# Cache pages over two DMA queues: GpSimd's queue takes two page units of three, SP's one of three, in place of one of two each

## The chip, the cores and the metric

One Trainium2 chip, one core. The metric is the device time of one execution, in microseconds (us). In the tables TensorE is PE (its weight load PEld), VectorE is DVE, ScalarE is ACT, GpSimd is POOL and SyncE is SP. SPq, ACTq and POOLq are the queues in which these engines issue DMAs.

## What is computed

One step of a decoder with two layers, for 512 prompt tokens and 8 samples with the same weights. Of the three branches of a layer only the sample attention over a paged cache matters here:

```python
ckv_past = cache_ckv[l, page_table].reshape(b_s_dec, past, KV_RANK)     # 8 samples x 32 pages of 128 x 256
kr_past = cache_krope[l, page_table].reshape(b_s_dec, past, ROPE_DIM)   # 32 wide
s_past = (jnp.einsum('bthr,bsr->bhts', q_lat, ckv_past)
          + jnp.einsum('bthd,bsd->bhts', q_rope, kr_past))
...
pr = jax.nn.softmax(sc, axis=-1).astype(ckv_past.dtype)
o_lat = (jnp.einsum('bhts,bsr->bthr', pr[..., :npast], ckv_past)
         + jnp.einsum('bhts,bsr->bthr', pr[..., npast:], ckv_new))
```

Each page is read twice in a layer: transposed, with its rotated part, as keys (144 KB), and plain as values (128 KB). Everything is float32; the page numbers come from `page_table` at run time.

## The kernel before

**Order.** TensorE runs one fixed list of groups (`plan()`): projections, prompt attention, then the key stage, the value stage, the gated linear attention, the output projections and the feed-forward part. The key stage reads 32 key units, the value stage 64 value units; between the units TensorE runs slices of large projections (the fillers `KEY_FILLERS`, then `P1c` and `g1c`). A projection takes its weights from slabs that ACT's queue loads.

**Units.** A key unit `w` is eight pages (four samples, two pages of each), eight DMAs of 144 KB. A value unit `u` is four pages, four DMAs of 128 KB. TensorE reads key units 0 to 31 in order, and then value units 0 to 63: four in a burst, a projection, four in a burst, a projection, and so on.

**Slots.** Keys go into five slots (`KEY_SLOT`; from unit 12 on four slots in turn). Values go into eleven and from unit 33 on nine slots (`VALUE_SLOT`). A unit may be issued once the unit that held its slot has been read: `read K{...}` and `read V{...}` at L2413, L2426, L2495 and L2505; the first value units wait for the last key units or for an earlier group (`SLOT_LEFT`). TensorE waits for `keys w` (L2021) and `values u` (L2052), which its unit's last DMA completes.

**Queues.** Each queue issues in program order, and a wait holds up all that stands behind it. SP's queue takes the even key units and the even value units, GpSimd's the odd ones. Before a unit is issued, `page_numbers` (L667, a register load from `ptab`, shown as L669) reads eight page numbers into registers of the issuing engine. For keys that is once for each unit. For values the eight numbers serve two units, `q` = 0 and 1. SP's queue also carries other transfers at fixed places in its list of keys: `ha_keep`, `wa2`, and behind the unit with i = 5 the store `new_gmlp_v_sample` (L2421). ScalarE waits for that store (`out vs`, L1522) before it rounds the first of the `hb` tiles (L1365).

After its last value unit SP loads `wuvf` and others; GpSimd waits for `pe Us1` and clears the `AT` tiles (L2512).

Of the kernel before, what the change touches and what calls it, by code (L numbers as in the profile page):

```python
# [36 lines left out]
KEY_HOLDER = [max((v for v in range(w) if KEY_SLOT[v] == KEY_SLOT[w]), default=None) for w in range(32)]  # L37
FIRST_SLOTS, LATER_SLOTS = (7, 8, 0, 1, 2, 3, 4, 5, 6, 9, 10), (0, 1, 2, 3, 4, 5, 6, 9, 10)
VALUE_SLOT = [FIRST_SLOTS[u % 11] if u < 33 else LATER_SLOTS[(u - 33) % 9] for u in range(64)]
VALUE_HOLDER = [max((v for v in range(u) if VALUE_SLOT[v] == VALUE_SLOT[u]), default=None) for u in range(64)]  # L40
SLOT_LEFT = {7: "pe mx3", 8: "pe mx3", 0: "read K28", 1: "read K28", 2: "read K29", 3: "read K29",
             4: "read K30", 5: "read K30", 6: "read K31", 9: "read K31", 10: "read K31"}
# [138 lines left out]
class Signals:  # L181
# [30 lines left out]
    def upto(self, event, layer=None):  # L212

        if not self.known:
            return self.sem("pages_loaded"), 16
        layer = self.layer if layer is None else layer
        key, value = self.known[layer, event] if (layer, event) in self.known else self.known[-1, event]
        return self.sem(key), value
# [178 lines left out]
def trunk(nc, a, known):  # L397
# [6 lines left out]
    with stack:  # L404
        S = Signals(nc, stack, known)
        mark, upto, own = S.mark, S.upto, S.own
# [118 lines left out]
        vpg = [sb(f"vpg{i}", [128, 4, KVR]) for i in range(V_SLOTS)]  # L525
# [141 lines left out]
        def page_numbers(engine, u):  # L667

            return nc.values_load_multi_w_load_instructions(  # L669
                ptab[0:1, 8 * u:8 * u + 8], engines=[engine], min_val=0, max_val=pool_pages - 1,  # L670
                skip_runtime_bounds_check_because="the table was clamped to the pool on the chip")[1]
# [1677 lines left out]
        def _(sp):  # L2349
# [13 lines left out]
            for l in range(DEPTH):  # L2363
# [31 lines left out]
                sp.dma_start(fold[:, :, :], a["c_fold"].rearrange("p (a b) -> p a b", a=2)).then_inc(*mark("wuk_loaded", "ld wukT", 16))  # L2395

                sp.wait_ge(*upto("pages clamped"))
                for i in range(16):
                    numbers = page_numbers(mybir.EngineType.SP, 2 * i)
                    w = 2 * i  # L2400
                    if i == 1:
                        sp.wait_ge(*upto("pe q7"))
                        sp.wait_ge(*upto("pe k3"))
                    if i == 2:
                        sp.wait_ge(*upto("free o5"))
                        sp.dma_start(a["ha_keep"][:, 0:3, :], oa[:, 0:3, :]).then_inc(*mark("ha_kept", None, 16))
                        sp.wait_ge(*upto("pe s7b"))
                    if i == 4:
                        sp.wait_ge(*upto("free o7"))
                        sp.dma_start(wa2[:, :], a["w_a2"][bass.ds(l, 1), :, :].rearrange("a r c -> r (a c)")).then_inc(*mark("wa2_loaded", "ld wa2", 16))  # L2410
                        sp.dma_start(a["ha_keep"][:, 3:4, :], oa[:, 3:4, :]).then_inc(*mark("ha_kept", "ha kept", 16))
                    if KEY_HOLDER[w] is not None:
                        sp.wait_ge(*upto(f"read K{KEY_HOLDER[w]}"))  # L2413
                    for q in range(2):
                        for bj in range(4):
                            sp.dma_start(key_page(w, bj, q),
                                         a["cache_keys"][bass.ds(l, 1), bass.ds(numbers[4 * q + bj], 1), :, :].rearrange("a n p c -> p (a n c)")).then_inc(
                                *mark(f"keys_loaded{KEY_SLOT[w]}", f"keys {w}" if q and bj == 3 else None, 16))
                    if i == 5:
                        sp.wait_ge(*upto("vn"))  # L2420
                        sp.dma_start(a["new_gmlp_v_sample"][bass.ds(l, 1), :, :, :].rearrange("a p k b -> p (a k) b"), vf[:, :, TP:T]).then_inc(*mark("vs_stored", "out vs", 16))  # L2421
                for i in range(16):
                    numbers = page_numbers(mybir.EngineType.SP, 2 * i)
                    for q in range(2):
                        u = 4 * i + 2 * q
                        sp.wait_ge(*upto(SLOT_LEFT[VALUE_SLOT[u]] if VALUE_HOLDER[u] is None else f"read V{VALUE_HOLDER[u]}"))  # L2426
                        for bj in range(4):
                            sp.dma_start(vpg[VALUE_SLOT[u]][:, bj, :],
                                         a["cache_vals"][bass.ds(l, 1), bass.ds(numbers[4 * q + bj], 1), :, :].rearrange("a n p r -> p (a n r)")).then_inc(
                                *mark(f"values_loaded{VALUE_SLOT[u]}", f"values {u}" if bj == 3 else None, 16))  # L2430

                sp.dma_start(wuvf[:, :, :], a["w_uv"][bass.ds(l, 1), :, :].rearrange("a (k p) m -> p (a k) m", p=128)).then_inc(*mark("wuvf_loaded", "ld wuvf", 16))
                sp.wait_ge(*upto("pe P17"))
# [25 lines left out]
        @block.gpsimd  # L2459
        def _(pool):  # L2460
            S.enter(-1)
            pool.wait_ge(*upto("pages clamped"))
            for l in range(DEPTH):
                S.enter(l)
                S.last = None
                pool.wait_ge(*upto("pe nq"))
                if l:
                    pool.wait_ge(*upto("pe dn7", l - 1))
                numbers = page_numbers(mybir.EngineType.Pool, 1)
                for p in range(7):  # L2470
                    pool.dma_start(key_page(1, p // 2, p % 2),  # L2471
                                   a["cache_keys"][bass.ds(l, 1), bass.ds(numbers[4 * (p % 2) + p // 2], 1), :, :].rearrange("a n p c -> p (a n c)")).then_inc(
                        *mark("keys_too_loaded3", None, 16))
                pool.wait_ge(*upto("root n1"))
                for k in range(4):
                    pool.wait_ge(*upto(f"free v{k}"))
                    pool.tensor_tensor(vf[:, k, :], vf[:, k, :], rs[:, :], ALU.mult).then_inc(*mark("pool_step"))
                    if k == 0:
                        continue
                    pool.wait_ge(*own())  # L2480
                    pool.tensor_tensor(sq[0][:, :], vf[:, 0, :] if k == 1 else sq[0][:, :], vf[:, k, :], ALU.add).then_inc(*mark("pool_step", "v summed" if k == 3 else None))
                pool.wait_ge(*upto("out kr"))
                pool.wait_ge(*upto("lo krot"))
                pool.wait_ge(*upto("kn"))
                numbers = page_numbers(mybir.EngineType.Pool, 1)
                pool.dma_start(key_page(1, 3, 1),
                               a["cache_keys"][bass.ds(l, 1), bass.ds(numbers[7], 1), :, :].rearrange("a n p c -> p (a n c)")).then_inc(
                    *mark("keys_too_loaded3", "keys 1", 16))
                pool.wait_ge(*upto("pe q7"))
                pool.wait_ge(*upto("pe k3"))  # L2490
                pool.wait_ge(*upto("pe s7b"))
                for w in range(3, 32, 2):
                    numbers = page_numbers(mybir.EngineType.Pool, w)
                    if KEY_HOLDER[w] is not None:
                        pool.wait_ge(*upto(f"read K{KEY_HOLDER[w]}"))  # L2495
                    for q in range(2):
                        for bj in range(4):
                            pool.dma_start(key_page(w, bj, q),  # L2498
                                           a["cache_keys"][bass.ds(l, 1), bass.ds(numbers[4 * q + bj], 1), :, :].rearrange("a n p c -> p (a n c)")).then_inc(
                                *mark(f"keys_too_loaded{KEY_SLOT[w]}", f"keys {w}" if q and bj == 3 else None, 16))  # L2500
                for i in range(16):
                    numbers = page_numbers(mybir.EngineType.Pool, 2 * i + 1)
                    for q in range(2):
                        u = 4 * i + 2 * q + 1
                        pool.wait_ge(*upto(SLOT_LEFT[VALUE_SLOT[u]] if VALUE_HOLDER[u] is None else f"read V{VALUE_HOLDER[u]}"))  # L2505
                        for bj in range(4):
                            pool.dma_start(vpg[VALUE_SLOT[u]][:, bj, :],  # L2507
                                           a["cache_vals"][bass.ds(l, 1), bass.ds(numbers[4 * q + bj], 1), :, :].rearrange("a n p r -> p (a n r)")).then_inc(
                                *mark(f"values_too_loaded{VALUE_SLOT[u]}", f"values {u}" if bj == 3 else None, 16))
                pool.wait_ge(*upto("pe Us1"))  # L2510
                for p in range(2):
                    ins = pool.memset(ATs[p][:, :, :, :], 0.0)  # L2512
                ins.then_inc(*mark("blocks_cleared", "AT empty"))
                pool.wait_ge(*upto("values 63"))

    return S.at

# [39 lines left out]
```

## Time and profile before

| | before |
|---|---|
| three runs | 2096.12, 2097.95 and 2099.93 us; median 2097.95 |
| the profiled execution | 2098.95 us, span 2097.3 us, mean granted clock 0.988 |
| TensorE busy | 2049.4 us (98%) |
| VectorE, ScalarE busy | 1038.1 us (49%), 719.9 us (34%) |
| GpSimd busy | 298.0 us (14%), nearly all of it DMA issues |
| value pages | 256 DMAs on SP's queue, 256 on GpSimd's |
| key pages | 256 on SP's queue, 256 on GpSimd's |

Layer 0 has its key stage from about 195 to 324 us of the span and its value stage from about 336 to 443 us; layer 1 has them from 1233 to 1362 and from 1374 to 1482 us. "Busy" is the share of time in which an engine works on something; a timeline row gives the start, the length from the first to the last of a merged group, the engine, the line, what is written and from what, the count, and in brackets how long the engine had been idle and what ended that. "issue" there is time in which it waited for nothing that the profile shows.

### The profile page before, as it was taken

To read this page: it belongs to the slowest core of one execution; us is meant where nothing else is said; L and a number is where in the kernel's file an instruction comes from. 1 tells how busy PE (TensorE), PEld (TensorE's weight loads), DVE (VectorE), ACT (ScalarE), POOL (GpSimd) and SP (SyncE) were. 2 spreads that over 40 slices of the span, in tenths; PEclk is the share of its full clock that TensorE was granted. 3 is DMA by queue.
4 is the path that set the end of the run, shared out by engine and by line. 5 is a ranking of instruction groups with operands and counts; after the bars stand their busy time and mean duration, and the time that the engine had idled before them with its cause. 6 is when DMAs were issued, how large, how long until landed. Compare 5 with 4: busy or idle time off the path is not lost.

```text
span 2097.3 us, 50031 instructions
## 1 busy us (share of the span) xinstructions
PE 2049.4 (98%) x21100; PEld 1938.8 (92%) x21100; DVE 1038.1 (49%) x1602; ACT 719.9 (34%) x1135; POOL 298.0 (14%) x534
## 2 busy tenths in 40 slices
PE   8999999999999999999999999999999999999998
PEld 8888888889999999999998888888899999999998
DVE  6666523365755444433356654233666554444324
ACT  4444214155333322222234441142653332222221
POOL 0202455510000000000001034556000000000000
PEclk9999999999999999999999999999999999999999
DMA  6315999952332333333343268999424323333232
GB/s 218 125 57 165 305 350 331 345 198 66 117 102 82 100 93 91 100 86 91 96 151 112 84 198 304 359 327 351 129 65 136 97 90 91 93 91 99 84 93 77
DMA packets 165558, 322.45 MB, mean 154 GB/s; under 512 B 24419, under 2 KB 104854, under 8 KB 164822
## 3 DMA queue, kind: packets, MB, share of 16 engines
q10 hardware_dynamic: 46944, 147.87, 23.2%
q1 hardware_dynamic: 93814, 100.04, 14.5%
q0 software_dynamic: 24576, 71.34, 9.7%
q8 instruction: 167, 2.74, 0.5%
q14 instruction: 57, 0.47, 0.1%
HBM read 307.08 MB, written 12.08 MB: 152 GB/s over the span
## 4 chain that ended last, share of the span: by engine, by line
PE 85%; DVE 9%; ACT 2%; issue 1%; DMA 1%; ACTq 0%; SPq 0%; DVEq 0%
PE PS L1778 25%; PE PS L1780 24%; PE PS L1779 24%; PE PS L2025 3%; PE PS L2055 3%; DVE wl L688 2%; PE PS L2030 1%; PE PS L1831 1%; PE PS L1817 1%; ACT P L1448 1%; DVE P L853 1%; DMA vpg<-in_cache_vals 1%; ACT wh L1347 1%; DVE PTl L695 1%; PE PS L2185 0%
## 5 line engine op out<-in xcount | busy, mean ns | idle before, releaser
L1778 PE MATMUL PS<-hh,wh 128*128 128x260 f32 x3008 | 866.9, 288 | 11.4 <-DVE wl L688 8.4
L1780 PE MATMUL PS<-hl,wh 128*128 128x260 f32 x3008 | 854.3, 284 | 0.0
L1779 PE MATMUL PS<-hh,wl 128*128 128x260 f32 x3008 | 853.4, 284 | 0.0
L1778 PEld LDWEIGHTS PS<-hh,wh 128*128 128x128 f32 x3008 | 571.2, 190 | 26.7 <-issue 15.1
L1780 PEld LDWEIGHTS PS<-hl,wh 128*128 128x128 f32 x3008 | 571.5, 190 | 0.0
L1779 PEld LDWEIGHTS PS<-hh,wl 128*128 128x128 f32 x3008 | 570.9, 190 | 0.2
L688 DVE TENSOR_TENSOR wl<-raw,wh 128x1024 fp32r<-128x1024 f32 (+4 forms) x326 | 359.5, 1103 | 321.6 <-ACT wh L1347 321.1
L1347 ACT ACTIVATE wh<-raw 128x1024 fp32r<-128x1024 f32 (+4 forms) x326 | 304.8, 937 | 457.6 <-PE PS L1780 452.0
L1778 PE MATMUL PS<-fh,wh 128*128 128x260 f32 x704 | 199.3, 283 | 0.0
L1780 PE MATMUL PS<-fl,wh 128*128 128x260 f32 x704 | 198.7, 282 | 0.0
L1779 PE MATMUL PS<-fh,wl 128*128 128x260 f32 x704 | 198.6, 282 | 0.0
L2507 POOL DMA_DIRECT2D vpg<-in_cache_vals x256 | 137.4, 537 | 90.5 <-PE PS L2055 60.3
L1779 PEld LDWEIGHTS PS<-fh,wl 128*128 128x128 f32 x704 | 132.6, 188 | 0.1
L1780 PEld LDWEIGHTS PS<-fl,wh 128*128 128x128 f32 x704 | 132.6, 188 | 0.0
L1778 PEld LDWEIGHTS PS<-fh,wh 128*128 128x128 f32 x704 | 132.5, 188 | 0.1
L1511 ACT ACTIVATE gsig<-gsig 128x520 f32<-128x520 f32 x48 | 30.6, 638 | 234.1 <-DVE gsig L990 234.0
L990 DVE TENSOR_TENSOR gsig<-PS,rs 128x520 f32<-128x520 f32 x48 | 33.6, 700 | 142.1 <-PE PS L1780 141.5
L2471 POOL DMA_DIRECT2D kx_most<-in_cache_keys x14 | 7.7, 547 | 670.9 <-issue 670.4
L1281 DVE TENSOR_TENSOR fsig<-PS,rs 128x520 f32<-128x520 f32 x44 | 30.8, 700 | 135.2 <-PE PS L1780 134.9
L1736 ACT ACTIVATE fsig<-fsig 128x520 f32<-128x520 f32 x44 | 28.2, 640 | 195.9 <-DVE fsig L1281 195.9
L2498 POOL DMA_DIRECT2D kpg<-in_cache_keys x112 | 60.1, 537 | 206.3 <-issue 152.2
L1780 PE MATMUL PS<-ml,wh 128*128 128x260 f32 x256 | 72.3, 283 | 0.0
(351 smaller groups left out, 3036.3 us busy)
## 6 DMA issues: line engine op xcount, KB each, us to landing
raw<-in_wpack ACTq DMA_DIRECT2D x238, 512.0 KB, 3.6
vpg<-in_cache_vals SPq DMA_DIRECT2D x256, 128.0 KB, 6.2
vpg<-in_cache_vals POOLq DMA_DIRECT2D x256, 128.0 KB, 5.4
kpg<-in_cache_keys SPq DMA_DIRECT2D x224, 144.0 KB, 4.4
kpg<-in_cache_keys POOLq DMA_DIRECT2D x112, 144.0 KB, 4.7
ky<-in_cache_keys POOLq DMA_DIRECT2D x96, 144.0 KB, 4.2
raw<-in_wpack ACTq DMA_DIRECT2D x48, 256.0 KB, 3.3
raw<-in_wpack ACTq DMA_DIRECT2D x16, 384.0 KB, 3.2
```

The costliest lines, as they stand in the source:

```text
L688: dve.tensor_tensor(wl[s][:, 0:n], raw[s][:, 0:n], wh[k % W_RING][:, 0:n].bitcast(F32), ALU.subtract).then_inc(*mark("w_low_ready", f"wlo ...
L990: dve.tensor_tensor(halves(gsig[m % 2][:, :]), pair(f"g{j}{m}"), halves(rs[:, :]), ALU.mult).then_inc(*mark("gate_scaled", f"gate {j}{m}"))
L1281: dve.tensor_tensor(halves(fsig[f % 2][:, :]), pair(f"gt{f}"), halves(rs[:, :]), ALU.mult).then_inc(*mark("gate_scaled", f"scaled {f}"))
L1347: act.activation(wh[k % W_RING][:, 0:n], raw[k % RAW_RING][:, 0:n], ACT.Copy).then_inc(*mark("w_high_ready", f"whi {k}"))
L1511: act.activation(gsig[m % 2][:, :], gsig[m % 2][:, :], ACT.Sigmoid).then_inc(*mark("act_step", f"sig {j}{m}"))
L1778: pe.matmul(out, w[0], x[0], start=first, stop=False)
L1779: pe.matmul(out, w[1], x[0], start=False, stop=False)
L1780: return pe.matmul(out, w[0], x[1], start=False, stop=last)
L2025: ins = pe.matmul(out[32 * bj:32 * bj + 32, q, :], qlz[:, kk, 4 * g + bj, :], pages[:, :, PAGE * kk:PAGE * kk + PAGE], start=(g, kk) == (0 ...
L2055: ins = pe.matmul(bank("O")[r, 256 * g:256 * g + 256], pT[c % 2][:, col % 4, r], vpg[VALUE_SLOT[u]][:, bj, :], start=False, stop=u == 63)
L2498: pool.dma_start(key_page(w, bj, q), a["cache_keys"][bass.ds(l, 1), bass.ds(numbers[4 * q + bj], 1), :, :].rearrange("a n p c -> p (a n c) ...
L2507: pool.dma_start(vpg[VALUE_SLOT[u]][:, bj, :], a["cache_vals"][bass.ds(l, 1), bass.ds(numbers[4 * q + bj], 1), :, :].rearrange("a n p r -> ...
```

## The change

Two lists say which units SP's queue takes: key units 0, 2, 5, 8, ..., 29 and value units 0, 3, 6, ..., 63. GpSimd's queue takes the others. Both value loops now run over units and read the page numbers for each unit, of which it uses four. The places of SP's other transfers are tied to the same units or to the index in the shorter list: the ones at i = 4 (unit 8) move to i = 3 (unit 8), the one at i = 2 now stands ahead of unit 5, and the one at i = 5 stands behind unit 14 in place of 10. GpSimd's last wait is for `values 62`, its own last unit now.

```diff
+SP_KEYS = [0] + list(range(2, 32, 3))
+SP_VALUES = list(range(0, 64, 3))
...
-                for i in range(16):
-                    numbers = page_numbers(mybir.EngineType.SP, 2 * i)
-                    w = 2 * i
+                for i, w in enumerate(SP_KEYS):
+                    numbers = page_numbers(mybir.EngineType.SP, w)
...
-                    if i == 4:
+                    if i == 3:
...
-                for i in range(16):
-                    numbers = page_numbers(mybir.EngineType.SP, 2 * i)
-                    for q in range(2):
-                        u = 4 * i + 2 * q
-                        sp.wait_ge(*upto(SLOT_LEFT[VALUE_SLOT[u]] if VALUE_HOLDER[u] is None else f"read V{VALUE_HOLDER[u]}"))
...
+                for u in SP_VALUES:
+                    numbers, q = page_numbers(mybir.EngineType.SP, u // 4 * 2 + u % 2), u % 4 // 2
+                    sp.wait_ge(*upto(SLOT_LEFT[VALUE_SLOT[u]] if VALUE_HOLDER[u] is None else f"read V{VALUE_HOLDER[u]}"))
+                    for bj in range(4):
...
-                for w in range(3, 32, 2):
+                for w in [w for w in range(2, 32) if w not in SP_KEYS]:
                     numbers = page_numbers(mybir.EngineType.Pool, w)
...
-                for i in range(16):
-                    numbers = page_numbers(mybir.EngineType.Pool, 2 * i + 1)
-                    for q in range(2):
-                        u = 4 * i + 2 * q + 1
...
+                for u in [u for u in range(64) if u not in SP_VALUES]:
+                    numbers, q = page_numbers(mybir.EngineType.Pool, u // 4 * 2 + u % 2), u % 4 // 2
+                    pool.wait_ge(*upto(SLOT_LEFT[VALUE_SLOT[u]] if VALUE_HOLDER[u] is None else f"read V{VALUE_HOLDER[u]}"))
+                    for bj in range(4):
...
-                pool.wait_ge(*upto("values 63"))
+                pool.wait_ge(*upto("values 62"))
```

## Rows read from the trace of the kernel before

**Rows 1.** The page: busy time of the engines, share of the span.

```profile
PE 2049.4 (98%) x21100; PEld 1938.8 (92%) x21100; DVE 1038.1 (49%) x1602; ACT 719.9 (34%) x1135; POOL 298.0 (14%) x534
```

**Rows 2.** What TensorE waited for, whole span: total, times, longest (us).

```profile
PE PS L2055 <- DMA vpg<-in_cache_vals: 0.9, 1, 0.9
```

**Rows 3.** Busy time by stretch: key, value and next stage, layer 0.

```profile
core 0: us, PE busy (x) PEld busy (x) DVE busy (x) ACT busy (x) POOL busy (x), PEclk, DMA share, GB/s
195.00:324.00 129.00, 129.00 (x2240) 112.06 (x2229) 48.61 (x67) 24.09 (x31) 67.03 (x125) 1.00 0.95 319
...
335.80:442.60 106.80, 106.79 (x1130) 89.11 (x1129) 39.44 (x65) 33.52 (x49) 57.95 (x108) 1.00 0.99 341
442.60:500.00 57.40, 53.28 (x1229) 50.62 (x1227) 39.78 (x85) 36.83 (x73) 1.84 (x2) 0.94 0.28 79
```

**Rows 4.** GpSimd's value DMAs, 330 to 430 us: durations (ns), time to landing.

```profile
L2507 POOL DMA_DIRECT2D vpg<-in_cache_vals x108: 536/536/547, 337.4 to 428.3; - x108
...
DMA to landing us min/median/max: 2.9/5.6/8.0
```

**Rows 5.** Timeline of GpSimd in the value stage, layer 0.

```profile
350.50 2.30 POOL L2507 DMA_DIRECT2D vpg<-in_cache_vals  x4 [2.13 <-PE PS L2055]
353.66 2.30 POOL L2507 DMA_DIRECT2D vpg<-in_cache_vals  x4 [0.85 <-issue]
356.22 2.30 POOL L2507 DMA_DIRECT2D vpg<-in_cache_vals  x4 [0.25 <-issue]
359.39 0.54 POOL L2507 DMA_DIRECT2D vpg<-in_cache_vals  x1 [0.87 <-issue]
360.29 1.70 POOL L2507 DMA_DIRECT2D vpg<-in_cache_vals  x3 [0.36 <-issue]
```

**Rows 6.** GpSimd's loads of page numbers, 335 to 430 us (ns).

```profile
L669 POOLq TENSOR_LOAD <-ptab x13: 561/566/581, 339.1 to 422.5; - x13
```

**Rows 7.** Timeline of GpSimd from keys to values, layer 0 and layer 1.

```profile
294.26 4.65 POOL L2498 DMA_DIRECT2D ky<-in_cache_keys  x8 [3.68 <-PE PS L2030]
...
309.45 2.30 POOL L2498 DMA_DIRECT2D ky<-in_cache_keys  x4 [2.93 <-PE PS L2030]
312.62 2.32 POOL L2498 DMA_DIRECT2D ky<-in_cache_keys  x4 [0.87 <-issue]
315.60 4.64 POOL L2507 DMA_DIRECT2D vpg<-in_cache_vals  x8 [0.66 <-issue]
...
1354.09 4.70 POOL L2507 DMA_DIRECT2D vpg<-in_cache_vals  x8 [0.67 <-issue]
```

**Rows 8.** SP's value DMAs, 330 to 430 us: time to landing.

```profile
DMA to landing us min/median/max: 2.0/6.7/12.5
```

**Rows 9.** Timelines of SP and of ScalarE around the store of v.

```profile
221.23 0.59 SPq L2421 DMA_DIRECT2D out_new_gmlp_v_sample<-xT  x1
222.57 15.29 SPq L2416 DMA_DIRECT2D kpg<-in_cache_keys  x16
...
245.71 0.64 ACT L1365 ACTIVATE hbh<-yr 128x520 fp32r<-128x520 f32 x1 [3.46 <-DVE yr L944]
```

**Rows 10.** GpSimd's key DMAs, 240 to 315 us: time to landing.

```profile
DMA to landing us min/median/max: 3.1/4.5/6.3
```

**Rows 11.** Timeline of TensorE: key unit 31, late value bursts of both layers.

```profile
322.45 1.07 PE L2025 MATMUL PS<-ky,qlz 128*32 128x256 f32 x16
...
429.46 2.15 PE L2055 MATMUL PS<-vpg,pT 128*32 128x256 f32 x32
...
441.55 1.07 PE L2055 MATMUL PS<-vpg,pT 128*32 128x256 f32 x16
...
1469.57 1.07 PE L2055 MATMUL PS<-vpg,pT 128*32 128x256 f32 x16 [0.89 <-DMA vpg<-in_cache_vals]
```

**Rows 12.** Busy time and granted clock by stretch, behind the value stage.

```profile
457.00:466.90 9.90, 6.60 (x187) 5.77 (x185) 9.14 (x22) 8.87 (x21) 0.00 (x0) 1.00 0.29 82
466.90:470.30 3.40, 2.91 (x13) 2.91 (x14) 3.33 (x10) 0.63 (x1) 0.00 (x0) 0.50 0.57 155
```

More of the change, by code:

```diff
@@ L2421, in _ @@
                         sp.dma_start(a["new_gmlp_v_sample"][bass.ds(l, 1), :, :, :].rearrange("a p k b -> p (a k) b"), vf[:, :, TP:T]).then_inc(*mark("vs_stored", "out vs", 16))
-                for i in range(16):
-                    numbers = page_numbers(mybir.EngineType.SP, 2 * i)
-                    for q in range(2):
-                        u = 4 * i + 2 * q
-                        sp.wait_ge(*upto(SLOT_LEFT[VALUE_SLOT[u]] if VALUE_HOLDER[u] is None else f"read V{VALUE_HOLDER[u]}"))
[L2427 to L2430, printed above, removed]
+                for u in SP_VALUES:
+                    numbers, q = page_numbers(mybir.EngineType.SP, u // 4 * 2 + u % 2), u % 4 // 2
+                    sp.wait_ge(*upto(SLOT_LEFT[VALUE_SLOT[u]] if VALUE_HOLDER[u] is None else f"read V{VALUE_HOLDER[u]}"))
+                    for bj in range(4):
+                        sp.dma_start(vpg[VALUE_SLOT[u]][:, bj, :],
+                                     a["cache_vals"][bass.ds(l, 1), bass.ds(numbers[4 * q + bj], 1), :, :].rearrange("a n p r -> p (a n r)")).then_inc(
+                            *mark(f"values_loaded{VALUE_SLOT[u]}", f"values {u}" if bj == 3 else None, 16))
                 sp.dma_start(wuvf[:, :, :], a["w_uv"][bass.ds(l, 1), :, :].rearrange("a (k p) m -> p (a k) m", p=128)).then_inc(*mark("wuvf_loaded", "ld wuvf", 16))
@@ L2500, in _ @@
                                 *mark(f"keys_too_loaded{KEY_SLOT[w]}", f"keys {w}" if q and bj == 3 else None, 16))
-                for i in range(16):
-                    numbers = page_numbers(mybir.EngineType.Pool, 2 * i + 1)
-                    for q in range(2):
-                        u = 4 * i + 2 * q + 1
[L2505 to L2509, printed above, removed]
+                for u in [u for u in range(64) if u not in SP_VALUES]:
+                    numbers, q = page_numbers(mybir.EngineType.Pool, u // 4 * 2 + u % 2), u % 4 // 2
+                    pool.wait_ge(*upto(SLOT_LEFT[VALUE_SLOT[u]] if VALUE_HOLDER[u] is None else f"read V{VALUE_HOLDER[u]}"))
+                    for bj in range(4):
+                        pool.dma_start(vpg[VALUE_SLOT[u]][:, bj, :],
+                                       a["cache_vals"][bass.ds(l, 1), bass.ds(numbers[4 * q + bj], 1), :, :].rearrange("a n p r -> p (a n r)")).then_inc(
+                            *mark(f"values_too_loaded{VALUE_SLOT[u]}", f"values {u}" if bj == 3 else None, 16))
                 pool.wait_ge(*upto("pe Us1"))
```

## The prediction, made blind

> **What bounds the kernel now.** I read the summary page first: TensorE is busy for 98% of the span [rows 1]. A microsecond saved elsewhere is worth nothing then, and a microsecond in which TensorE has nothing to do is added whole. Next the list of what TensorE waited for: in the whole execution only 0.9 us, once, is a wait for pages [rows 2]. There is nothing to win at the pages, only something to lose. The table by stretch then says how near the loss is: in both page stages TensorE is busy from end to end, while the 16 DMA engines are busy for 0.95 and 0.99 of the time and GpSimd for 67 us of 129 (keys) and 58 us of 107 (values) [rows 3]. So the pages arrive just in time over nearly full DMA engines, and each of the two queues fills half of them. The reader should see that GpSimd's share of busy time is misleading: it counts the issues themselves, not what lies between them. That is read from the timeline of GpSimd.
>
> **What a unit costs GpSimd.** A value unit is four DMAs. Each issue takes 0.536 us [rows 4], and four in a row take 2.30 us [rows 5]. What comes before the next unit is decided by one thing. Units of one table entry (even and odd half) follow after 0.25 us: 353.66 to 356.22 is a period of 2.56 us. Where a new set of page numbers is read, the gap is 0.85 and 0.87 us although nothing is waited for: 350.50 to 353.66 is 3.16 us, 356.22 to 359.39 is 3.17 us [rows 5]. The read itself is a register load of 0.57 us [rows 6], after which the issue starts anew. A key unit is eight DMAs, 4.65 us, and always reads new numbers: 0.66 us to the next unit (from the end of the last key issue, 312.62 + 2.32, to 315.60) [rows 7].
>
> **The change, part by part.** (1) Keys: GpSimd gets 20 units from unit 2 on in place of 15, SP 10 in place of 15. (2) Values: GpSimd gets 42 of 64 in place of 32, SP 22. (3) The numbers are now read before each value unit, not before every second one. On SP this hides: it has 22 units left for 107 us, nearly 5 us for each. On GpSimd it sets the period: 3.17 us for each unit, where before it was 3.17 and 2.56 in turn. (4) On SP the store of the sample's v stands behind key unit 14 instead of 10; ScalarE waits for it before it rounds the first hb. That store went out at 221.23, unit 14 was out by 222.57 + 15.29 = 237.9, and ScalarE rounds at 245.71 [rows 9]. The store now goes out at about 238.3 and lands near 245.0, if it takes the median of a loaded SP queue, 6.7 us [rows 8]. That is in time by 0.7 us; ScalarE had idled 3.46 us before that operation. Cost nothing, and some 1 us if the store lands later and that cover is gone. (5) The last wait of GpSimd, the clearing of the blocks and the weights on ACT's queue keep their place.
>
> **Keys.** The stage reads 32 units in 129 us [rows 3], 4.03 us each. GpSimd must now fill two in each 12.1 us and needs 2 x (4.65 + 0.66) = 10.6 us. It holds, with little left. The second unit of a pair starts 5.31 - 4.03 = 1.3 us later than its slot allows. Unit 31 before: issued by 314.9, its last DMA begins at 314.4, lands after a median of 4.5 us [rows 10] at 318.9, and is read at 322.45 [rows 11]: 3.5 us to spare. After: unit 27 still starts at 294.26 (it waits for its slot), 28, 30 and 31 follow back to back, 3 x 5.31 = 15.9 us, so unit 31 starts at 310.2, ends at 314.9. Cost nothing. Upper bound: eight issues sometimes take longer, with a hole of 0.87 us between 309.45 and 312.62; one such hole in each of two units moves the start of the values from 315.5 to 317. I take 316.3, near the middle.
>
> **Values, layer 0.** TensorE reads the 64 units in 106.8 us [rows 3], 1.67 us each. For two units of three it needs one from GpSimd each 2.50 us; GpSimd delivers one each 3.17 us. It starts 20 us ahead, and loses 0.67 us on each unit. Slots do not hold it back: a slot is filled anew nine or eleven units after its last reading, and when GpSimd is behind, all of these have been read. The price is read at the last units. GpSimd's 40th value unit is V59, the last of the burst of four that TensorE reads at 429.46 in 2.15 us [rows 11]; V59 begins at about 431.0. New start of V59: 316.3 + 39 x 3.17 = 439.9. Its last DMA starts 1.76 us later, at 441.7, and lands after the median of 5.6 us [rows 4] at 447.3. TensorE stands 447.3 - 431.0 = 16.3 us, in several waits from about unit 23 on. V62, GpSimd's last and two periods later, lands at 453.6 and is read at 441.55 [rows 11]: 12.1 us, less than what is lost by then; V61 stands between the two. The rest costs nothing more.
>
> **Layer 1.** The values started at 1354.09 [rows 7]; with the same 0.7 us, 1354.8. V59: 1354.8 + 123.6 + 1.8 + 5.6 = 1485.8. It is read at 1470.0, the second unit of the burst at 1469.57 [rows 11]: 15.8 us.
>
> **Sum.** 16.3 + 15.8 = 32 us. The profiled execution took 2098.95 us around its span of 2097.3, 1.0 us above the median of 2097.95; 2097.95 + 32 = 2130. What follows the stage is TensorE's own work (53.3 us busy of 57.4 [rows 3]); of its 4 us of waits the delay may give back one.
>
> **Bounds.** Gap: if the 0.66 us behind a key unit held behind value units too, 39 x 0.2 = 8 us less in each layer: 2114. If half of the units ran with a hole like that at 359.39 (0.36 us, a unit of 2.60 in place of 2.30), 39 x 0.15 = 6 us more in each layer: 2142. Landing: the median of key pages, 4.5 us, takes 1.1 us off in each layer, and half way to the slowest, 8.0 us [rows 4], adds 1.2. Start of the values: -0.8 to +0.7 us for each layer.
>
> **The rivals.**
> A. *No change: the DMA engines set the pace.* They are busy for 0.99 of the value stage [rows 3] and move the same bytes. If the next unit's numbers were read while the issues before them still ran, the period would be 2.56 us: V59 at 315.5 + 39 x 2.56 = 415.3, landed at 422.7, 8 us before it is read, and the time stays at 2098. It decides from a period of (431.0 - 7.4 - 315.5)/39 = 2.77 us on: below it nothing is lost. Against it stand the gaps of 0.85 and 0.87 us [rows 5] with nothing waited for. The Trainium skill, "DMA: Bandwidth & Descriptors", section "Issuing engines are not separate DMA queues", states that DMAs of all three issuers run on the same 16 engines and that the issuer matters only for the time to initiate one, "usually small relative to the DMA itself". By that rule the time would be 2098. This trace agrees on the shared engines and not on "small": the initiation is 58 us of the 107 here.
>
> B. *The loss is only part of it*, by a period between 2.77 and 2.96 us: 2100 to 2114. Only the gap of 0.66 us [rows 7] speaks for it.
>
> C. *The keys stall too.* If the holes of 0.87 us come in each key unit, a pair costs 2 x 6.2 = 12.4 us of 12.1. The last 11 units lag by 11 x 0.15 to 0.3 us, and the values start up to 3 us later: 2130 + 2 x 3 = 2136. With 2 to 3 us more in each layer for a landing at the slow end (8.0 in place of 5.6 us), 2141.
>
> D. *The clock falls in the holes.* After 6.6 us of work in 9.9, TensorE was granted 0.50 of its clock, 1.2 GHz, for 3.4 us [rows 12]; over the value stage it had 1.00, 2.4 GHz [rows 3]. The new stage will be some 0.87 busy. While TensorE waits for GpSimd's pages a slower clock costs nothing; only a fall behind the last wait counts, 1.7 us each: it stays inside the range.
>
> **Chances.** Forecast (2114 to 2142): 0.72. C: 0.08. B: 0.08. A: 0.10. A small gain, by something not seen here: 0.02. The range 2112 to 2146 leaves out A, the small gain and most of B, just under 2 in 10, and takes in C and what lies above it by a hole in most units. A measurement of this kernel can tell 0.2% (4.2 us) from no change. Slower: 0.72 + 0.08 + 0.08 = 0.88; within: 0.10; faster: 0.02.
>
> **What would show it.** Right: waits of TensorE at the value matmuls for DMA of vpg, together about 32 us in 10 or more pieces, all in the last two thirds of the value stages and nearly none at the keys; GpSimd in that stage without waits for TensorE, periods of 3.17 us; a key stage still 129 us long, a value stage of some 123 us with the DMA engines' share down to about 0.86 (0.99 x 106.8/123); SP's page queue far ahead. Wrong: gaps of 0.25 us between GpSimd's units (A); waits at the key matmuls or key units beyond 5.5 us (C); a GpSimd that waits for slots would mean that my chain is not the bound.

## The result, and the profile after

| | before | after |
|---|---|---|
| median of the runs on one chip | 2097.03 us (4 runs) | 2132.85 us (4 runs, 2130.66 to 2136.13) |
| ratio | | 1.0171, 95% interval 1.0155 to 1.0187 |
| span of the profiled execution | 2097.3 us | 2130.5 us |

The change makes the kernel 36 us slower. The page of the kernel after, its summary lines and its queues:

```profile
span 2130.5 us, 50097 instructions
PE 2059.1 (97%) x21100; PEld 1943.4 (91%) x21100; DVE 1038.1 (49%) x1602; ACT 719.4 (34%) x1135; POOL 384.4 (18%) x694
...
q0 software_dynamic: 32256, 93.63, 13.0%
q1 hardware_dynamic: 70774, 77.75, 11.2%
```

The queue lines of the kernel before (packets, MB, share of the 16 engines' time):

```profile
q1 hardware_dynamic: 93814, 100.04, 14.5%
q0 software_dynamic: 24576, 71.34, 9.7%
```

22.3 MB have moved from q1 to q0, GpSimd's queue, and GpSimd is busy 86 us longer. What TensorE waited for, where [rows 2] had a single 0.9 us for pages (total us, times, longest):

```profile
PE PS L2057 <- DMA vpg<-in_cache_vals: 24.1, 15, 4.1
PE PS L1780 <- DVE wl L690: 9.4, 8, 1.8
...
PE PS L2027 <- DMA kpg<-in_cache_keys: 1.6, 2, 1.2
```

The value matmuls (L2057) wait 15 times for a page. The table by stretch of the kernel after; the stretches are the new key stage, the new value stage, and a piece of it (columns as in [rows 3]):

```profile
195.00:325.70 130.70, 129.35 (x2241) 112.46 (x2234) 48.69 (x67) 24.11 (x32) 83.89 (x156) 1.00 0.93 312
337.40:461.40 124.00, 113.00 (x1130) 92.20 (x1129) 39.40 (x65) 33.55 (x49) 75.62 (x141) 0.94 0.90 297
...
435.00:445.20 10.20, 7.52 (x46) 5.37 (x47) 1.66 (x2) 0.00 (x0) 7.39 (x15) 0.51 1.03 356
```

The key stage is 1.7 us longer, the value stage has grown from 106.8 to 124.0 us, and its DMA engines are no longer full (0.90 in place of 0.99): fewer bytes a microsecond arrive although the same bytes are wanted. In the third row TensorE ran at half its clock, 1.2 GHz, while GpSimd issued on as before.

The timeline of GpSimd in the value stage, answering to [rows 5], early and late:

```profile
361.35 2.31 POOL L2504 DMA_DIRECT2D vpg<-in_cache_vals  x4 [0.86 <-issue]
364.51 2.30 POOL L2504 DMA_DIRECT2D vpg<-in_cache_vals  x4 [0.85 <-PE PS L2057]
367.67 2.30 POOL L2504 DMA_DIRECT2D vpg<-in_cache_vals  x4 [0.86 <-issue]
...
433.88 2.30 POOL L2504 DMA_DIRECT2D vpg<-in_cache_vals  x4 [0.95 <-issue]
436.84 2.29 POOL L2504 DMA_DIRECT2D vpg<-in_cache_vals  x4 [0.66 <-PE PS L2057]
440.08 2.30 POOL L2504 DMA_DIRECT2D vpg<-in_cache_vals  x4 [0.95 <-issue]
443.05 2.29 POOL L2504 DMA_DIRECT2D vpg<-in_cache_vals  x4 [0.66 <-issue]
```

It is one unbroken beat: 3.16 us early, 3.24 and 2.96 in turn late (3.10 on average). "<-PE" in some of the brackets is no wait for a slot: those gaps are the same 0.85 and 0.66 us as their neighbours'. Why the late gaps alternate by 0.29 us is open. The register load stands before each unit (GpSimd's loads in the value stage of the kernel after, then the landing of its value DMAs from another view of the same stretch):

```profile
L671 POOLq TENSOR_LOAD <-ptab x35: 562/565/573, 337.3 to 444.8; - x35
...
DMA to landing us min/median/max: 2.2/4.1/7.2
```

The start of the values on GpSimd and the unit that sets the loss, V59, in both layers; first GpSimd, then TensorE (kernel after; V59 is the last 8 matmuls of the 32 at 448.50, and the 8 at 1501.38):

```profile
311.17 2.30 POOL L2497 DMA_DIRECT2D ky<-in_cache_keys  x4 [0.67 <-issue]
314.00 2.31 POOL L2497 DMA_DIRECT2D ky<-in_cache_keys  x4 [0.53 <-issue]
316.98 2.29 POOL L2504 DMA_DIRECT2D vpg<-in_cache_vals  x4 [0.66 <-issue]
...
1369.48 2.32 POOL L2504 DMA_DIRECT2D vpg<-in_cache_vals  x4 [0.67 <-issue]
...
1493.83 2.33 POOL L2504 DMA_DIRECT2D vpg<-in_cache_vals  x4 [0.96 <-issue]
```

```profile
435.46 1.93 PE L2057 MATMUL PS<-vpg,pT 128*32 128x256 f32 x16 [2.65 <-DMA vpg<-in_cache_vals]
439.62 0.66 PE L2057 MATMUL PS<-vpg,pT 128*32 128x256 f32 x4 [2.22 <-DMA vpg<-in_cache_vals]
...
448.50 1.94 PE L2057 MATMUL PS<-vpg,pT 128*32 128x256 f32 x32
...
1501.38 0.64 PE L2057 MATMUL PS<-vpg,pT 128*32 128x256 f32 x8 [2.21 <-DMA vpg<-in_cache_vals]
```

Layer 0: V59's issue starts at 440.08, and TensorE reads it at about 449.8 (the last 0.6 us of the burst from 448.50), 18.8 us later than before [rows 11]. Layer 1: issue at 1493.83, reading at 1501.38, 31.4 us later than the 1470.0 of before. GpSimd's values began 15.4 us late there (1369.48 against 1354.09 [rows 7]), so this layer lost 16.0 us of its own.

Not all of the loss shows as waiting. In the two value stages TensorE was busy for 224.4 us in place of 213.7, with a mean granted clock of 0.94 and 0.97 in place of 1.00. These 10.7 us and the 23.2 us of added waits (24.1 in place of 0.9) are the 33.9 us by which the two stages grew (106.8 to 124.0 and 107.8 to 124.5 us).

### The profile page after: what moved, and what is told of

Read it like the earlier page. It is cut to its first block, busy times and chain, and to the rows that moved or that the text cites. A ratio compares the mean times of both kernels' runs of the same rounds, so it can differ in the third digit from the quotient of the medians.

```text
span 2130.5 us, 50097 instructions
## 1 busy us (share of the span) xinstructions
PE 2059.1 (97%) x21100; PEld 1943.4 (91%) x21100; DVE 1038.1 (49%) x1602; ACT 719.4 (34%) x1135; POOL 384.4 (18%) x694
## 4 chain that ended last, share of the span: by engine, by line
PE 75%; DVE 9%; issue 7%; ACT 3%; DMA 2%; POOLq 2%; POOL 1%; ACTq 0%; SPq 0%; DVEq 0%
PE PS L1780 22%; PE PS L1782 22%; PE PS L1781 22%; PE PS L2027 2%; DVE wl L690 2%; POOLq L671 1%; PE PS L1833 1%; PE PS L2032 1%; PE PS L2057 1%; DMA vpg<-in_cache_vals 1%; PE PS L1819 1%; ACT P L1450 1%; DVE P L855 1%; DMA kpg<-in_cache_keys 1%; ACT wh L1349 1%
## 5 line engine op out<-in xcount | busy, mean ns | idle before, releaser
L2504 POOL DMA_DIRECT2D vpg<-in_cache_vals x336 | 180.3, 537 | 85.9 <-issue 51.8
L2497 POOL DMA_DIRECT2D kpg<-in_cache_keys x224 | 120.7, 539 | 231.3 <-issue 165.4
L2057 PE MATMUL PS<-vpg,pT 128*32 128x256 f32 x1024 | 67.2, 391 | 24.1 <-DMA vpg<-in_cache_vals 24.1
```

The lines of the kernel that those rows point to most:

```text
L2057: ins = pe.matmul(bank("O")[r, 256 * g:256 * g + 256], pT[c % 2][:, col % 4, r], vpg[VALUE_SLOT[u]][:, bj, :], start=False, stop=u == 63)
L2497: pool.dma_start(key_page(w, bj, q), a["cache_keys"][bass.ds(l, 1), bass.ds(numbers[4 * q + bj], 1), :, :].rearrange("a n p c -> p (a n c) ...
L2504: pool.dma_start(vpg[VALUE_SLOT[u]][:, bj, :], a["cache_vals"][bass.ds(l, 1), bass.ds(numbers[4 * q + bj], 1), :, :].rearrange("a n p r -> ...
```

## The experiments

The theory: in the value stage GpSimd's issue period, with the register load in it, times the number of its units, sets when the last pages land. Rivals: the loss is made by the keys; it is made by the extra reads of numbers under any split; the full DMA engines or an uneven split set the pace.

Each time is a median, each ratio against runs of the kernel before on the same chip, and "wait" is TensorE's at the value matmuls in the profiled execution, both layers. The wait is less than the loss, since a part of the loss is matmuls at the lower clock.

| experiment | us | ratio, interval | wait, us |
|---|---|---|---|
| values only | 2131.35 | 1.0156, 1.0124 to 1.0187 | 23.6 |
| keys only | 2102.08 | 1.0011, 0.9996 to 1.0026 | 2.6 |
| numbers for each unit, even split | 2099.21 | 0.9999, 0.9983 to 1.0016 | 0.3 |
| one load of 16 for a pair | 2131.13 | 1.0147, 1.0115 to 1.0179 | 22.9 |
| two loads | 2131.63 | 1.0152, 1.0126 to 1.0178 | 25.4 |
| four numbers | 2118.72 | 1.0085, 1.0055 to 1.0114 | 12.5 |
| SP takes two of three | 2107.10 | 1.0034, 1.0014 to 1.0053 | 6.4 |
| sixteen numbers for each unit | 2172.25 | 1.0347, 1.0314 to 1.0380 | 48.8 |
| three of five | 2112.47 | 1.0067, 1.0046 to 1.0089 | 11.0 |
| no load | 2101.54 | 1.0018, 1.0001 to 1.0035 | 0.3 |

### The parts apart: values only, keys only, the reads only

Values only, as a diff to the kernel after:

```diff
-SP_KEYS = [0] + list(range(2, 32, 3))
+SP_KEYS = list(range(0, 32, 2))
...
-                    if i == 3:
+                    if i == 4:
```

> Keys split as before, values as in the changed kernel. Theory (GpSimd's issue period of 3.1 to 3.2 us in the value stage sets the end): nearly the whole loss stays, because the chain of 40 units starts only 1.4 us earlier; 2128 to 2132 us, and no wait at the key matmuls. Rival (the loss is made in the key stage, values inherit it): 2098 to 2105.

Measured 2131.35 us, 32 us above the kernel before on its chip: the loss of the change within the noise (1.0156 here, 1.0171 there). The expected start 1.4 us earlier did not come (V1 at 317.56 here, from a slow last key unit), and one key unit was waited for, for 1.5 us.

Keys only takes the two key loops of the kernel after and the value loops of the kernel before.

> Keys split as in the changed kernel, values as before. Theory: 2097 to 2101 us, at most 1.6 us of waits at the key matmuls in each layer. Rival (keys make the loss): 2115 or more.

Measured 2102.08 us, 1 us past the end of the theory's range; the ratio is 1.0011 with 1 inside its interval. The key part costs at most 5 us (1.0026) and cannot be told from nothing.

The reads only:

```diff
-SP_KEYS = [0] + list(range(2, 32, 3))
-SP_VALUES = list(range(0, 64, 3))
+SP_KEYS = list(range(0, 32, 2))
+SP_VALUES = list(range(0, 64, 2))
...
-                    if i == 3:
+                    if i == 4:
...
-                pool.wait_ge(*upto("values 62"))
+                pool.wait_ge(*upto("values 63"))
```

> Both stages split one to one as before, but the numbers are read before each value unit on both queues. Theory: 32 units x 3.17 = 101 us on GpSimd, under the 107 us of the stage, so the read alone costs next to nothing: 2097 to 2102 us. Rival (the read for each unit is the whole loss, whatever the split): 2120 or more.

Measured 2099.21 us, ratio 0.9999. With 32 units the longer period fits into the stage; the read for each unit is harmless until GpSimd has too many of them. Two rivals are gone: neither the keys nor the reads make the loss alone.

### The period, turned up and down

All of these keep two of three on GpSimd and the keys of the kernel after. First, one load for two units:

```diff
-                    numbers, q = page_numbers(mybir.EngineType.Pool, u // 4 * 2 + u % 2), u % 4 // 2
+                    row, q = u // 4 * 2 + u % 2, u % 4 // 2
+                    if u not in held:
+                        mate = (u + 1) // 4 * 2 + (u + 1) % 2
+                        first = min(row, mate)
+                        both = nc.values_load_multi_w_load_instructions(
+                            ptab[0:1, 8 * first:8 * first + 16], engines=[mybir.EngineType.Pool], min_val=0, max_val=pool_pages - 1,
...
+                        held = {u: both[8 * (row - first):8 * (row - first) + 8], u + 1: both[8 * (mate - first):8 * (mate - first) + 8]}
+                    numbers = held[u]
```

> The changed kernel, but GpSimd reads the numbers of two value units in one load of 16 registers, so every second unit follows without one. Theory (the load makes the gap, 0.86 against 0.25 us): mean period 2.87 us, V59 lands at 316.9 + 39 x 2.87 + 7.5 = 436 instead of 448 us, the loss falls from 35 to about 10 us: 2105 to 2112. Rival (the gap is the restart of the queue or the fill of the DMA ring, whatever is read): 2130 to 2135.

The number was wrong, 2131.13 us in place of 2105 to 2112, and the rival's number came. The timeline of this kernel's GpSimd and its loads show that the rival's reason is not right either:

```profile
395.84 2.30 POOL L2513 DMA_DIRECT2D vpg<-in_cache_vals  x4 [0.35 <-issue]
399.32 2.29 POOL L2513 DMA_DIRECT2D vpg<-in_cache_vals  x4 [1.17 <-issue]
401.96 2.30 POOL L2513 DMA_DIRECT2D vpg<-in_cache_vals  x4 [0.35 <-issue]
405.41 2.29 POOL L2513 DMA_DIRECT2D vpg<-in_cache_vals  x4 [1.15 <-issue]
```

```profile
L2506 POOLq TENSOR_LOAD <-ptab x17: 1050/1057/1082, 341.1 to 440.6; - x17
```

A pair takes 6.12 us (395.84 to 401.96), 3.06 a unit, close to the 3.10 of the kernel after in its late part. The load of 16 numbers takes 1.06 us, nearly twice the 0.565 of a load of 8. The unit without a load does follow at once (0.35 us); the one with it pays for both (1.17 us). Together that is 1.52 us of gaps for a pair, against 1.61 in the kernel after. The price goes with the numbers read, not with the number of loads.

The next was to add a second, equal load before each unit:

```diff
                     numbers, q = page_numbers(mybir.EngineType.Pool, u // 4 * 2 + u % 2), u % 4 // 2
+                    numbers = page_numbers(mybir.EngineType.Pool, u // 4 * 2 + u % 2)
```

> The changed kernel with the page numbers read twice before each value unit on GpSimd. Theory: the period grows by one load, 0.57 us, 39 x 0.57 = 22 us in each layer: 2170 to 2178. Rival (the DMA engines or the slots set the pace): no more than 2140.

It measured 2131.63 us, but this tells nothing of the theory: the same stretch holds 35 loads, as in the kernel after, so the second one was not in the program that ran. It stands as a repetition of the change (1.0152 here, 1.0171 there). The dose had to be given by width instead.

Four numbers, only those that the unit uses:

```diff
-                    numbers, q = page_numbers(mybir.EngineType.Pool, u // 4 * 2 + u % 2), u % 4 // 2
+                    at4 = 8 * (u // 4 * 2 + u % 2) + 4 * (u % 4 // 2)
+                    numbers, q = nc.values_load_multi_w_load_instructions(
+                        ptab[0:1, at4:at4 + 4], engines=[mybir.EngineType.Pool], min_val=0, max_val=pool_pages - 1,
...
```

> The changed kernel, but GpSimd's load before each value unit reads only the four numbers that it uses. If the load's time goes with the count (0.28 in place of 0.57 us): period 2.88, 2105 to 2112. If it is a fixed cost of one load: 2130 to 2135. The theory of the issue period allows both; it only says that time and period move together, 78 us of time for 1 us of period.

Measured 2118.72 us, between the two numbers expected. The load, and GpSimd's timeline:

```profile
L2502 POOLq TENSOR_LOAD <-ptab x35: 317/319/332, 337.6 to 436.7; - x35
```

```profile
397.67 2.30 POOL L2507 DMA_DIRECT2D vpg<-in_cache_vals  x4 [0.70 <-issue]
400.38 2.29 POOL L2507 DMA_DIRECT2D vpg<-in_cache_vals  x4 [0.41 <-issue]
403.38 2.30 POOL L2507 DMA_DIRECT2D vpg<-in_cache_vals  x4 [0.70 <-issue]
```

The load takes 0.319 us, the gaps are 0.41 and 0.70 in place of 0.66 and 0.95: each is shorter by 0.25 us, as the load is. That is 78 x 0.25 = 19.5 us less of loss. Measured against the kernel before on its own chip, the loss fell from 35.8 us to 19.4, by 16.4; the interval of the ratio (1.0055 to 1.0114, 12 to 24 us of loss) holds the 16.3 us that the theory leaves. The load is about 0.06 us plus 0.063 us for each number (0.319, 0.565, 1.057 us), so that half the numbers save a little less than half of it.

Sixteen numbers for each unit, the dose in the other direction:

```diff
-                    numbers, q = page_numbers(mybir.EngineType.Pool, u // 4 * 2 + u % 2), u % 4 // 2
+                    row, q = u // 4 * 2 + u % 2, u % 4 // 2
+                    first = min(row, 30)
+                    wide = nc.values_load_multi_w_load_instructions(
+                        ptab[0:1, 8 * first:8 * first + 16], engines=[mybir.EngineType.Pool], min_val=0, max_val=pool_pages - 1,
...
+                    numbers = wide[8 * (row - first):8 * (row - first) + 8]
```

> The changed kernel, but GpSimd's load before each value unit reads 16 registers in place of 8. The runs before showed that the load takes 0.32, 0.57 and 1.08 us for 4, 8 and 16 numbers. Theory (the load stands in GpSimd's issue period, and the period in the time): the period grows by 0.51 us, 39 x 0.51 = 20 us in each layer on top of the changed kernel: 2168 to 2176. Rival (the DMA engines or the slots set the pace): no more than 2140.

Measured 2172.25 us, in the theory's range: 73.9 us above the kernel before on its chip, 38 more than the change's 35.8, where the theory adds 40. The load (1.053 us) and the beat of this kernel:

```profile
L2503 POOLq TENSOR_LOAD <-ptab x36: 1049/1053/1077, 336.6 to 464.0; - x36
```

```profile
401.04 2.30 POOL L2509 DMA_DIRECT2D vpg<-in_cache_vals  x4 [1.44 <-issue]
404.49 2.29 POOL L2509 DMA_DIRECT2D vpg<-in_cache_vals  x4 [1.15 <-issue]
408.22 2.30 POOL L2509 DMA_DIRECT2D vpg<-in_cache_vals  x4 [1.44 <-PE PS L2057]
```

And none at all. GpSimd's value units all use the numbers of table row 1, so this kernel reads other pages than the reference for them; the bytes, the count of issues and the waits are those of the kernel after:

```diff
+                numbers = page_numbers(mybir.EngineType.Pool, 1)
                 for u in [u for u in range(64) if u not in SP_VALUES]:
-                    numbers, q = page_numbers(mybir.EngineType.Pool, u // 4 * 2 + u % 2), u % 4 // 2
+                    q = u % 4 // 2
```

> The changed kernel without any load of page numbers in GpSimd's value stage: all of its value units read the eight pages of one table row, so the sample attention is computed on wrong pages; the bytes, the issues and the waits are the same. Theory: period 2.4 to 2.7 us, under the 2.77 at which the stage begins to lose: 2098 to 2103. Rival (two thirds of the bytes on GpSimd's queue are too much for it, whatever the load): 2120 or more.

Measured 2101.54 us, ratio 1.0018. GpSimd's timeline, and the table row of its value stage:

```profile
395.83 4.24 POOL L2505 DMA_DIRECT2D vpg<-in_cache_vals  x8 [0.21 <-PE PS L2057]
400.27 2.12 POOL L2505 DMA_DIRECT2D vpg<-in_cache_vals  x4 [0.20 <-issue]
404.29 2.12 POOL L2505 DMA_DIRECT2D vpg<-in_cache_vals  x4 [1.89 <-PE PS L2057]
```

```profile
335.80:442.60 106.80, 106.78 (x1131) 89.42 (x1124) 39.56 (x67) 35.18 (x51) 74.20 (x140) 1.00 0.99 341
```

GpSimd now has real waits for slots (1.89 us), TensorE is busy throughout, and the DMA engines are as full as before the change (0.99, 341 GB/s), with two thirds of the value pages on GpSimd's queue. The queue carries them; what is left, 3 us of 2098, is no more than the changed keys may cost (2.4 us of this run's waits are at the key pages). What the queue cannot do is read the numbers and keep up.

The edit took away more than the load. With fixed page numbers the address arithmetic in front of GpSimd's DMAs went as well (8 `FUSED_REGOPS` for the 168 DMAs of layer 0; the kernel after has one for each DMA), and four issues take 2.12 us in place of 2.30. So the period fell to 2.33 us, 0.2 us below the 2.56 of a unit without a load [rows 5]. That too lies under 2.77, so the verdict does not hang on it, but the point at 0 numbers is not a pure dose of the load. Nor were the repeated pages landed sooner: the medians are 5.4 us on GpSimd's queue and 6.7 on SP's, against 5.4 and 6.2 before.

### The share

The mirror, values only: SP takes two of three, GpSimd one, keys as before.

```diff
-SP_VALUES = list(range(0, 64, 3))
+SP_VALUES = [u for u in range(64) if u % 3 != 1]
...
```

> The mirror of the change, values only: SP takes two value units of three, GpSimd one, keys as before. Theory (the issue period of the queue decides, not an uneven split): SP issues a unit in 1.9 + 0.73 = 2.63 us, two in 5.3 us where TensorE reads three in 5.0; 43 units fall 5 us behind a lead of 20: 2097 to 2102. Rival (an uneven split costs by itself, since the fuller queue lands later): 2115 or more.

Measured 2107.10 us, 1.0034: a fifth of the loss, outside what either theory expected. A queue that is slower than TensorE again explains the most of it, with another period. SP's issues are not all of the shortest length (its value issues in the value stage):

```profile
L2427 SPq DMA_DIRECT2D vpg<-in_cache_vals x140: 332/333/1474, 337.7 to 436.6; - x140
```

Some take up to 1.47 us. From the first of the 140 issues to the last (337.7 to 436.6) are 34.75 units in 98.9 us, 2.85 us each where I had 2.63 and TensorE wants 2.50. What stretches single issues was not tried. The DMA engines were nearly full as well (0.99 busy from 395 to 420 us), and the longest wait, 2.0 us at 419.39, was for a page that landed 9.1 us after its issue, the slowest of the stage; this run does not part the two. The median landing of SP's value DMAs fell from 6.2 to 4.3 us with the fuller share, so the fuller queue did not land later.

Three of five on GpSimd, keys as before:

```diff
-SP_VALUES = list(range(0, 64, 3))
+SP_VALUES = [u for u in range(64) if u % 5 in (0, 3)]
...
```

> GpSimd takes three value units of five in place of two of three, keys as before. Its period stays at 3.1 to 3.2 us, but V59 is only its 36th unit: 315.6 + 35 x 3.15 + 7.5 = 433.4 us against a reading at 431.0, so 2 to 3 us are lost in each layer: 2101 to 2107. Rival (any share over one half costs in proportion): 2112 or more.

Measured 2112.47 us, 5 us above the theory's range and at the edge of the rival's. A loss in proportion to the share above one half would have been 0.1/0.167 of 35.8, an estimate of 21 us; 14.1 us came. The timeline of GpSimd shows what the sum had left out:

```profile
331.53 2.30 POOL L2504 DMA_DIRECT2D vpg<-in_cache_vals  x4 [0.97 <-issue]
337.52 2.29 POOL L2504 DMA_DIRECT2D vpg<-in_cache_vals  x4 [3.69 <-PE PS L2057]
```

The eleven slots are full when GpSimd has issued its sixth unit, V9, and before the seventh, V11, it waits 3.69 us in place of some 0.9 until TensorE has read the first value. 2.8 us of lead are lost in each layer. V59 was read 6.7 us later than before in layer 0 (437.67) where the sum had 2.4: 2.8 of the 4.3 us between are this wait, the others a start 0.6 us later, a slightly longer beat and a landing 0.4 us longer. With two of three this wait vanished, because GpSimd had filled its share of the eleven slots just as TensorE began (V11 at 338.9 against a reading at 337.4). The slots bound the lead; a period above TensorE's pace then eats it.

No version here beats the kernel before, and none could by pages: TensorE waits for them for 0.9 us in all [rows 2].

## Why the prediction was right, step by step

**The period.** I took 3.17 us from the gap with a load. Measured over the 39 units up to V59: 316.98 to 440.08 is 3.16 us each, and 1369.48 to 1493.83 is 3.19 us. The step from the rows of before to the period of the kernel after held, and it carries 124 of the 131 us of each layer's chain. That it is the load that makes the gap was argued then; three doses (4, 8, 16 numbers: 2118.7, 2132.9, 2172.3 us) show it now, and with no load, where the issues were shorter too, it was 2101.5.

**The start.** 316.3 expected, 316.98 measured: unit 27 started 0.5 us later than before, at 294.72, and of the three units behind it, which ran back to back, 28 and 31 had a hole of 0.53 us each. In layer 1 the start was 15.4 us late, not 0.7, because layer 0's loss stood ahead of it; only differences count there, 16.0 us against 15.8.

**V59 as the unit that sets the loss.** Its issue was expected at 439.9 and came at 440.08; its landing was expected at 447.3 and came at 447.7, 5.8 us after the last of its four issues. In layer 1 the same page landed at 1501.34 and was read at 1501.38. In layer 0 TensorE came to V59 at 449.8 only, 2.1 us after it had landed.

**The clock, rival D, was priced somewhat low in layer 0.** I held that a slower clock costs nothing while TensorE waits for pages, and 1.7 us for a fall behind the last wait. TensorE ran at 1.2 GHz from 435.0 to 445.2, across the last wait (2.22 us, for V55, ended at 439.62) and into the projection behind it. From there to the burst with V59 it took 8.9 us, in place of 6.5 before (422.97 to 429.46), and so it came to V59 after its pages and did not wait. The loss of layer 0 was 18.8 us in place of 16.3: 0.4 us by the landing of V59, and 2.1 us by this. In layer 1 there was a wait right at V59, and the loss was 16.0 for 15.8.

**The waits.** I expected about 32 us of them, from about unit 23 on. There were 24.1 us in 15 pieces, the first for V31 in layer 0 (ended at 386.79) and for V29 in layer 1. The rest of the loss was there as 10.7 us of slower matmuls: most of this took the place of waiting, since V59 was read 2.1 us after its landing in layer 0 and right at it in layer 1.

**Keys.** "Cost nothing" was nearly right: 1.6 us of waits in the profiled execution, 1.0011 for the keys alone. SP's unit 29 was the one that came late, 1.20 us: the last of its eight DMAs landed 12.0 us after its issue at 305.17. I had looked at GpSimd's units alone.

```profile
317.23 1.07 PE L2027 MATMUL PS<-kpg,qlz 128*32 128x256 f32 x16 [1.20 <-DMA kpg<-in_cache_keys]
```

**The store of v** was mis-sized. Expected to land near 245.0, it held ScalarE until 249.35, 3.6 us later than before, with its idle time put down to the store:

```profile
249.35 1.17 ACT L1367 ACTIVATE hbh<-yr 128x520 fp32r<-128x520 f32 x2 [6.94 <-DMA out_new_gmlp_v_sample<-xT]
```

The issue came at 238.42 as expected; it was the landing that took 10.9 us in place of 6.7. The 6.7 was the median of other transfers, SP's value pages; this store itself had taken 7.1 and 7.8 us in the kernel before. It cost nothing that the keys-only run, which has it too, could show.

**The sum.** 32 us expected, 35.8 us measured between the medians, 33.2 between the two spans. Cut at the edges of the value stages, the 33.2 us are 1.6 before the first, 17.2 in it, 4.1 given back from there to the second (931.3 to 927.2 us), 16.7 in the second, and 1.8 behind it (615.6 to 617.4 us). I had 1 us given back. A part of the 4.1 lies right behind the first value stage, where TensorE was granted 0.97 of its clock over 57.6 us against 0.94 in [rows 3], an estimate of 1.7 us. The rest of it and the 1.8 us are not settled; no run here can tell them from the scatter of the clock. That the total came so near is in part luck: against my 32.1 us, layer 0 was off by +2.5 up to V59 (the keys' 1.6 included), the part between by -4.1, layer 1 by +0.9 and the part behind it by +1.8, and these nearly cancel.

**Rival A and the rule of the Trainium skill.** The Trainium skill, "DMA: Bandwidth & Descriptors", section "Issuing engines are not separate DMA queues", says that the issuing engine matters only by the time to initiate a DMA. The no-load run agrees: with the same split its ratio was 1.0018. The Trainium skill, in the same section, calls this time "usually small relative to the DMA itself". For a single DMA that is so here too, 0.536 us of issue for 3.9 us to landing. For a stream of them it is not the right measure: 2.3 us of issues and 0.8 us of gap for 512 KB stand against 1.5 us in which the 16 engines move as much at the 341 GB/s of [rows 3].

## What to carry to other kernels

A queue that issues DMAs with page numbers read at run time has a period, here 2.3 us of issues and 0.66 to 0.95 us of gap with the register load in it, and a share of the work is a count times that period: compare it with the consumer's pace before moving work between queues. Read it off the timeline between two units with nothing waited for, and not off the busy share, which here said 61% (75.62 of 124.00 us) while the queue could not keep up. Then find the unit whose landing is latest against its reading; that one difference is the price in time, and the waits ahead of it are contained in it. What comes on top is work that runs at the lower clock behind the last wait, 2.1 us here.

## What the runs showed of the hardware

GpSimd's register load costs by the number: 0.319 us for 4, 0.565 for 8, 1.057 for 16 values, and all of it shows in the gap between two groups of DMA issues (0.41 and 0.70, 0.66 and 0.95, 1.15 and 1.44 us). One load of 16, 1.057 us, saves next to nothing against two of 8, 1.130 us.

With two thirds of the pages on one queue, DMAs landed sooner and not later on both: GpSimd's value DMAs 3.9 us in place of 5.4 in the median, SP's 4.3 in place of 6.2. The engines were less full because the issues came later. The no-load run parts the two: with the same share and the engines 0.99 busy, the medians were 5.4 and 6.7 us. The landing time was a sign of the load and not of the queue's share. The mirror run had 4.6 and 4.3 us.

Single DMAs of SP's queue landed late while the medians stayed at 4 to 7 us: 10.9 us for the store of v, 12.0 us for the last page of key unit 29. What holds them is open.
